# Feed-forward entry from the undivided state, with the reciprocal roots applied to each up product

### What does this kernel compute?

```python
def rms_norm_2(x, g):
    y = xf * lax.rsqrt(jnp.mean(xf * xf, axis=-1, keepdims=True) + NORM_EPS)
    return (y * g.astype(jnp.float32)).astype(x.dtype)

def conv_ffn(x, w_up, w_conv, w_down):       # w_up 1024 x 5632, w_conv 3 taps, w_down 2816 x 1024
    h = causal_dwconv(x @ w_up, w_conv)
    gate, up = jnp.split(h, 2, axis=-1)
    return (jax.nn.silu(gate) * up) @ w_down

for l in range(2):
    ...
    x = x + rms_norm_2(mix, norm_mix_post[l])
    f = conv_ffn(rms_norm_2(x, norm_ffn_pre[l]), ffn_up[l], ffn_conv_w[l], ffn_down[l])
    x = x + rms_norm_2(f, norm_ffn_post[l])
```

### What was edited?

The state is turned by a plain transpose as it is, half a tile at a time as it becomes ready. The diagonal of reciprocal roots is still built; a matmul of ones with it, after the first up product, gives a row of the roots on all partitions, and VectorE copies it to `rstd_row`. VectorE multiplies each up product by this row as it leaves the banks, into `ff_in`, and taps are taken from there. The root of tile 1 is taken after the splits of the state, and the hidden chunk of piece n is formed in the step of piece n + 1 (the last one in its own step).

```diff
+            def turn_state(name):
+                banks = [free(name, n) for n in range(4)]
+                for t in range(TT):
+                    if t > 0:
+                        b = free("up_first")
+                        for _ in range(3):
+                            pe.matmul(m.ps[:, b, :], m.c("ones"), m.c("iota"), start=True, stop=True)
+                    for c in range(KC):
+                        if c == 0:
+                            signalled(pe, l, "x_half", t + 1)
+                        if c == KC // 2:
+                            signalled(pe, l, "x_ready", 2 + t + 1)
+                        cols = slice(c % 2 * SEQ + t * P, c % 2 * SEQ + (t + 1) * P)
+                        mm = pe.transpose(m.ps[:, banks[c // 2], cols], m.x_tok[:, t, c * P:(c + 1) * P], m.c("ident"))
+                        if t == TT - 1 and c % 2:
+                            mm.then_inc(filled[banks[c // 2]], 1)
+
+            def row_of_roots(name, first):
+                b = free(name)
+                for t in range(TT):
+                    signalled(pe, l, "scaled", first + t + 1)
+                    mm = pe.matmul(m.ps[:, b, t * P:(t + 1) * P], m.c("ones"), scale_eye[:, t, :], start=True, stop=True)
+                mm.then_inc(filled[b], 1)
...
-            turn("turn_ffn", 2)
+            turn_state("turn_ffn")
...
                         entry_product([free("up_first", j) for j in range(2)], i, lambda k, j: (j * KC + k) * P, KC)
+                        row_of_roots("ffn_row", 2)
...
             load_roots()
-            for t in range(TT):
-                root_of_sum("out", (t,))
-                root_of_halves(2, t)
+            root_of_sum("out", (0,))
+            root_of_halves(2, 0)
+            root_of_sum("out", (1,))
             for c in range(KC):
...
+            root_of_halves(2, 1)
             split_piece(PIECE_FFN + 1)
             split_piece(PIECE_FFN + 2)
...
                     if n == 0:
-                        for j in range(2):
-                            await_filled(act, l, "up_first", j)
+                        await_drained(act, l, "up_first", 1)
                     else:
-                        await_filled(act, l, "up", n)
+                        await_drained(act, l, "up", n)
...
-                        ins = act.activation(ff[:, n % 2, j, :], m.ps[:, b, at:at + SEQ], ACT.Copy,
+                        ins = act.activation(ff[:, n % 2, j, :], ff_in[:, n % 2, j, :], ACT.Copy,
...
-            for t in range(TT):
-                post_norm("out", 2 + t, 1, (t,), halves=True)
-                scales(4 - 1 + t, (t,))
+            post_norm("out", 2, 1, (0,), halves=True)
+            add_eps(0)
+            scales(3, (0,))
+            post_norm("out", 3, 1, (1,), halves=True)
             for c in range(KC):
...
+            add_eps(1)
+            scales(4, (1,))
+            b = await_filled(dve, l, "ffn_row")
+            dve.tensor_copy(rstd_row[:, :], m.ps[:, b, 0:SEQ]).then_inc(drained[b], 1)
+            dve.drain()
             split_low(PIECE_FFN + 1)
             split_low(PIECE_FFN + 2)
+
+            def scaled_in(n):
+                row = rstd_row[:, :].rearrange("p (o t) -> p o t", o=1).to_broadcast([P, 2, SEQ])
+                if n == 0:
+                    b, b_next = (await_filled(dve, l, "up_first", j) for j in range(2))
+                    dve.tensor_tensor(ff_in[:, 0, :, :], m.ps[:, b:b + 2, 0:SEQ], row, ALU.mult).then_inc(drained[b], 1)
+                    dve.drain().then_inc(drained[b_next], 1)
+                else:
+                    b = await_filled(dve, l, "up", n)
+                    dve.tensor_tensor(ff_in[:, n % 2, :, :], two(m.ps[:, b, :]), row, ALU.mult)
+                    dve.drain().then_inc(drained[b], 1)
...
                 if kind == "up":
+                    scaled_in(n)
+                    if n > 0:
+                        hidden(n - 1)
                     signalled(dve, l, "tap_scaled", n + 1)
                     for back in (1, 2):
...
-                                x, m.ps[:, b, at:at + SEQ - back],
+                                x, ff_in[:, n % 2, j, 0:SEQ - back],
...
-                if kind == "up":
+                if kind == "up" and n == FF - 1:
                     hidden(n)
```

More of the change, by code:

```diff
@@ L2556, in _units @@
         use(("up_first", j), 3 + j)
+    use(("ffn_row", 0), 5)
     for i in range(1, FF):
@@ L2660, in layers_part @@
         hid_lo = ffn.enter_context(nc.sbuf_tensor("hid_lo", [P, 4, SEQ], F32R))
+        ff_in = ffn.enter_context(nc.sbuf_tensor("ff_in", [P, 2, 2, SEQ], F32))
     slices = sb("slices", [P, len(KEPT), 2, SEQ])
@@ L2671, in layers_part @@
     ret_sq = sb("ret_sq", [P, 2, SEQ])
+    rstd_row = sb("rstd_row", [P, SEQ])
     s_ = {n: slices[:, i, :, :] for i, n in enumerate(KEPT)}
@@ L2715, in two @@
         return x.rearrange("p (c t) -> p c t", c=2)
[L2717 to L2721, removed]
     def raw_uses(s):
@@ L2798, in turn @@
                 banks = [free(name, n) for n in range(4)]
-                for _ in range(0 if first > 0 else 3 if l > 0 else 2):
+                for _ in range(3 if l > 0 else 2):
                     pe.matmul(m.ps[:, banks[0], :], m.c("ones"), m.c("iota"), start=True, stop=True)
                 for t in range(TT):
[L2803 to L2806, removed]
                     signalled(pe, l, "scaled", first + t + 1)
@@ L3142, in layers_scalar @@
                     if n == 0:
-                        for j in range(2):
-                            await_filled(act, l, "up_first", j)
+                        await_drained(act, l, "up_first", 1)
                     else:
-                        await_filled(act, l, "up", n)
+                        await_drained(act, l, "up", n)
                     if n >= 2:
                         signalled(act, l, "hid_done", n - 1)
-                    for j, (b, at) in enumerate(up_halves(n)):
-                        ins = act.activation(ff[:, n % 2, j, :], m.ps[:, b, at:at + SEQ], ACT.Copy,
+                    for j in range(2):
+                        ins = act.activation(ff[:, n % 2, j, :], ff_in[:, n % 2, j, :], ACT.Copy,
                                              scale=ff_taps[:, 2, j * FF + n:j * FF + n + 1])
@@ L3196, in post_norm, with add_eps @@
                         dve.drain().then_inc(S["x_ready" if c else "x_half"], 1)
-                    signalled(dve, l, "half_squared", t + 1)
-                    dve.tensor_scalar(ss[:, 0, t, 0:1], ss[:, 0, t, 0:1], m.c("eps"), None, ALU.add)
-                    dve.drain().then_inc(S["half_eps"], 1)
+            def add_eps(t):
+                signalled(dve, l, "half_squared", t + 1)
+                dve.tensor_scalar(ss[:, 0, t, 0:1], ss[:, 0, t, 0:1], m.c("eps"), None, ALU.add)
+                dve.drain().then_inc(S["half_eps"], 1)
             def split_y(c):
@@ L3387, in layers_vector @@
                 if kind == "up":
+                    scaled_in(n)
+                    if n > 0:
+                        hidden(n - 1)
                     signalled(dve, l, "tap_scaled", n + 1)
                     for back in (1, 2):
-                        for j, (b, at) in enumerate(up_halves(n)):
+                        for j in range(2):
                             x = ff[:, n % 2, j, back:]
-                            ins = dve.scalar_tensor_tensor(
-                                x, m.ps[:, b, at:at + SEQ - back],
+                            dve.scalar_tensor_tensor(
+                                x, ff_in[:, n % 2, j, 0:SEQ - back],
                                 ff_taps[:, 2 - back, j * FF + n:j * FF + n + 1], x, ALU.mult, ALU.add)
-                            if back == 2 and (n == 0 or j == 1):
-                                ins.then_inc(drained[b], 1)
                         dve.drain()
```

### What does the profiler show before the change?

The page is one execution under the profiler, slowest core; times in us unless marked ns, Lnnn a source line. Parts: engine busy times, 40 slices in busy tenths (PEclk is TensorE's granted clock), DMA queues, the critical chain, the costliest instruction groups (busy, mean ns, idle before and its releaser), DMA issues.

```text
span 1355.0 us, 22776 instructions
## 1 busy us (share of the span) xinstructions
PE 1160.0 (86%) x9669; PEld 919.5 (68%) x9669; DVE 737.7 (54%) x1120; ACT 487.1 (36%) x657; POOL 2.6 (0%) x11
## 2 busy tenths in 40 slices
PE   7999989997657366564739999999999999999998
PEld 6998778973213121221314998999998998999997
DVE  5487655852101010010104898877777899877776
ACT  4543435330000000000004546644446556644444
POOL 0000000000000000000000000000000000000000
PEclk9999999998878697788869999999999999999999
DMA  8842225999999999999999646566655436566650
GB/s 270 281 149 63 65 80 210 342 405 416 426 427 424 428 427 424 429 426 427 426 419 361 212 149 179 160 201 186 187 156 179 156 127 181 172 189 187 187 156 31
DMA packets 180986, 349.52 MB, mean 258 GB/s; under 512 B 8140, under 2 KB 154737, under 8 KB 167954
## 3 DMA queue, kind: packets, MB, share of 16 engines
q1 hardware_dynamic: 180394, 347.40, 70.6%
q10 hardware_dynamic: 488, 0.62, 0.2%
HBM read 346.93 MB, written 3.43 MB: 259 GB/s over the span
## 4 chain that ended last, share of the span: by engine, by line
PE 66%; DMA 17%; DVE 3%; issue 2%; SPq 1%; ACT 1%; DVEq 1%; ACTq 0%
PE ps L2868 25%; PE ps L2904 12%; DMA expert_ring<-in_w_expert_up 7%; PE ps L2058 6%; DMA expert_top<-in_w_expert_up 4%; PE ps L2089 4%; DMA expert_early<-in_w_expert_up 2%; DMA expert_ring<-in_w_expert_gate 2%; PE ps L225 2%; PE ps L2046 2%; PE ps L1708 2%; PE ps L2103 2%; PE ps L254 2%; PE ps L2880 2%; PE ps L2842 2%
## 5 line engine op out<-in xcount | busy, mean ns | idle before, releaser
L3216 DVE TENSOR_TENSOR w_lo<-expert_early,w_hi 128x2048 fp32r<-128x2048 f32 x80 | 182.8, 2291 | 25.7 <-ACT w_hi L3010 22.9
L2058 PE MATMUL ps<-expert_ring,w_slot 128*32 128x512 f32 x640 | 113.6, 712 | 96.7 <-DMA expert_ring<-in_w_expert_gate 40.9
L2131 DVE TENSOR_TENSOR hT<-ps,hT 128x512 f32<-128x512 f32 x8 | 8.5, 1068 | 340.9 <-PE ps L2058 340.9
L3010 ACT ACTIVATE w_hi<-expert_early 128x2048 fp32r<-128x2048 f32 x80 | 153.0, 1918 | 56.5 <-PE ps L2904 34.1
L2058 PEld LDWEIGHTS ps<-expert_ring,w_slot 128*32 128x32 f32 x640 | 30.3, 129 | 159.5 <-issue 159.5
L2868 PE MATMUL ps<-x_hi,w_hi 128*128 128x256 f32 x960 | 134.2, 282 | 0.0
L2868 PE MATMUL ps<-x_hi,w_lo 128*128 128x256 f32 x960 | 134.1, 282 | 0.0
L2868 PE MATMUL ps<-x_lo,w_hi 128*128 128x256 f32 x960 | 132.3, 280 | 0.0
L2868 PEld LDWEIGHTS ps<-x_hi,w_hi 128*128 128x128 f32 x960 | 122.9, 188 | 3.8 <-issue 1.6
L2868 PEld LDWEIGHTS ps<-x_hi,w_lo 128*128 128x128 f32 x960 | 123.0, 190 | 0.0
L2868 PEld LDWEIGHTS ps<-x_lo,w_hi 128*128 128x128 f32 x960 | 121.0, 188 | 0.0
(11 more groups left out here) (531 smaller groups left out, 2095.5 us busy)
## 6 DMA issues: line engine op xcount, KB each, us to landing
expert_ring<-in_w_expert_gate SPq DMA_DIRECT2D x22, 2048.0 KB, 29.4
expert_ring<-in_w_expert_up SPq DMA_DIRECT2D x18, 2048.0 KB, 29.3
expert_early<-in_ffn_up SPq DMA_DIRECT2D x36, 1024.0 KB, 6.0
expert_ring<-in_w_expert_down SPq DMA_DIRECT2D x14, 2048.0 KB, 29.8
w_slot<-in_w_in SPq DMA_DIRECT2D x26, 1024.0 KB, 5.5
expert_early<-in_w_in SPq DMA_DIRECT2D x20, 1024.0 KB, 5.5
expert_early<-in_ffn_down SPq DMA_DIRECT2D x18, 1024.0 KB, 4.9
expert_early<-in_w_expert_gate SPq DMA_DIRECT2D x6, 2048.0 KB, 26.9
```

The source lines that it names most:

```text
L2058: mm = pe.matmul(m.ps[rows_of(e), b, :], x_quad[:, k, rows_of(e)], w[e][:, k, :], start=(k == 0), stop=(k == KC - 1))
L3010: act.activation(w_hi[:, half_slot(l, i), :], raw_slot(m, i), ACT.Copy).then_inc(S["w_hi"], 1)
L3216: dve.tensor_tensor(w_lo[:, s, :], raw_slot(m, i), w_hi[:, s, :].bitcast(F32), ALU.subtract).then_inc(S["w_lo"], 1)
```

### What were the times without the change?

| | |
|---|---|
| time, median of 3 | 1358.11 us (1356.71 to 1358.75) |
| profiled execution | 1356.83 us, its span 1355.0 us |
| mean granted TensorE clock | 0.939 |
| busy over the span | TensorE 1160.0 us (86%), VectorE 737.7 us (54%), ScalarE 487.1 us (36%) |
| feed-forward loop of layer 2, 1174 to 1343 us | TensorE 169.0, VectorE 127.4, ScalarE 81.2 us of 169 |

### What was expected?

TensorE was taken to set the pace; per layer -0.5 us at the entry, +1.4 and +0.6 us of waits in the loop make +1.5, about +3 us for two layers: 1360.8 us, 8 in 10 between 1356.5 and 1364.0.

### What happened to the run time?

Change in run time: +0.33%.

The changed kernel took 1362.63 us (median of 7, 1360.55 to 1365.52), the kernel before beside it 1358.57 us (median of 7). The ratio is 1.0033, 95% interval 1.0021 to 1.0044: slower by 0.3%. The profiled execution took 1360.55 us, its span is 1358.8 us, the mean granted clock 0.937.

What follows compares the result with a forecast made beforehand.

Steps and rivals of the forecast that it cites:

- The entry's gain: Feed-forward entry: transposes wait only for the state, 16 matmul records a tile become 8; about 2.4 us gained a layer.
- What the entry gives back at once: Feed-forward entry: row of roots on TensorE, 0.5 us, and a wait of the second up product, 1.2 us.
- The first down product's wait: Feed-forward loop: VectorE's step of 6.1 us falls behind over four up products, so TensorE waits 1.4 us for the hidden chunk.
- The last down product's wait: Loop end: multiply and hidden chunk before the taps take 1.4 us against 0.8 us of slack; 0.6 us of wait.
- The sum: One layer: -0.5 + 1.4 + 0.6 = +1.5 us; two layers about +3 us.
- The strongest way to the other side: VectorE meets the first down product, the entry keeps 2 us a layer: about 1355 us; faster by over 0.2% had 0.10.
- the moved hidden chunks: Loop: first hidden chunk comes after the next piece's multiply and one more split, near 1186.2 us, with TensorE there at 1184.9.

### Why was the prediction right?

The main cause of the slowdown: VectorE has to multiply every up product (128x512, 0.69 us) before any tap is taken, so hidden chunks come later than the down products that need them; and the root of tile 1, taken late at the entry, holds up the second up product and starts VectorE's loop later still. Four kernels separate the parts: the new entry and the new loop each by itself, and the new entry without the late root, with the old and with the new loop. In all but the new loop by itself the up products are not divided by their roots. In two layers, counted in the traces, the early turning of the state gives 5.0 us; the late root and its row take 3.9 us; the new loop takes 3.6 us; and 1.8 us more is lost only where both are there. That makes the 4.25 us. In device times: new entry with the old loop 1357.04 us, old entry with the new loop 1361.63 us, both 1362.63 us, none 1358.6 us.

Point by point:

- **The entry's gain, forecast as 2.4 us a layer, was 2.5.** The forecast said that the transposes would wait only for the state, that a tile's 16 matmul records would become 8, and that TensorE's 0.68 us wait would go. The first up product now starts 4.50 us after tile 0's first transpose, before it was 7.01 us; with the late root and the row left out and the old loop, each layer was 2.49 us shorter, so nothing else hid in it. The terms that the forecast named (0.68, half of 2.05, half of 1.95 us) add up to 2.7 us and not to the 2.4 us it wrote: a record's length reaches over the start of the next, and from start to start the transposes saved 0.91 and 0.77 us and the stretch between them 0.83 us. Eight transposes took 0.88 us from the first to what followed (1157.38 to 1158.26 us), the eight fp32 matmuls before took 1.79 us (1155.62 to 1157.41 us). The Trainium skill, page "TensorE: Matmul & The Clock Gate", section "Terms", calls transpose mode 4 times faster for fp32, without saying than what; against plain fp32 matmuls of the same shape the trace shows 2.0 times, and the measurement decides.
- **What the entry gives back at once, forecast as 0.5 us for the row and 1.2 us of wait, was 1.8 us.** The second up product's end, counted from tile 0's first transpose, moved from 18.42 to 17.72 us: 0.7 us is left of the 2.5. The wait for `w_hi` is listed with 0.76 us, a shorter one for `w_lo` comes behind it in the same product, which takes 6.13 us instead of 5.68. The forecast wrote 0.5 us as what is left, though its own terms (2.4 less 0.5 and 1.2) leave the 0.7 that was measured.
- **The first down product's wait, forecast as 1.4 us, was 1.1 and 1.2 us by the profile and 1.35 us by the clock, and that the number fits is partly luck.** Counted from tile 0's first transpose, this product's start moved, in layer 2, from 0.70 us ahead of the old one to 0.64 us behind. Part of the reason held: the step of VectorE was forecast with 6.1 us against TensorE's 5.7 and is 6.2 us (the multiplies of pieces 1 and 2 start at 1179.19 and 1185.41 us), and four up products follow one another before the first down product. But the forecast let VectorE's loop start when it did before. Two shifts that it did not count nearly cancel: in layer 2, from the first matmul that turns tile 0 to VectorE's first multiply of an up product, it is 15.41 us with the old entry and the new loop, 13.21 us with the early entry and no late root, and 15.89 us in the changed kernel. Without the late root, and with the new loop kept, the wait is 0.35 us.
- **The last down product's wait, forecast as 0.6 us, is the term that was mis-sized: with what follows from it, it cost 1.5 us in layer 1 and 1.3 us in layer 2.** The forecast took a slack of 0.8 us and 1.4 us of work put before the taps, as if VectorE were free when the last up product was there. It was not. The rows of the kernel before, the end of the last up product (the start of the down product) and the taps after it:

```profile
1337.65 1.09 PE L2904 MATMUL ps<-w_hi,hid_hi 128*128 128x512 f32 x4
...
1337.85 0.84 ACT L3150 ACTIVATE ff<-ps,ff_taps 128x256 f32<-128x256 f32 x2 [2.42 <-PE ps L2868]
...
1338.72 1.82 DVE L3392 SCALAR_TENSOR_TENSOR ff<-ps,ff_taps,ff 128x255 f32<-128x255 f32 x4 [0.16 <-ACT ff L3150]
```

  ScalarE began its tap 0.20 us after the product's end. In the changed kernel VectorE meets piece 20 in time (its multiply at 1334.67 us, after 1.36 us of idle time), but the step takes it 6.30 us against 5.67 us of TensorE, and it comes to piece 21 0.6 us late: the multiply began 0.83 us after the product's end (1340.14 to 1340.97 us). The last chunk then came 6.65 us after the up product instead of 4.77, 1.9 us later, and in layer 2 the down product began 1.12 us later; 0.19 us more is lost behind its start (to the end of the span 11.76 us before, 11.95 us after). In layer 1 it began 1.41 us later, 0.35 us of it from VectorE's idle time without a releaser (0.54 us instead of 0.19), and 0.06 us is lost behind.
- **The sum, forecast as 1.5 us a layer and 3 us in all, was 2.1 and 4.25 us in the traces, 4.1 us between the medians.** With the entry's 0.7 us in place of the 0.5 the forecast's own terms give 1.3 us a layer, so the last wait accounts for the whole 0.8 us by which they fall short. The forecast of 1360.8 us was 1.8 us low: 1.25 us by this sum, mostly the last wait, and the rest mainly because 3 us on the 1358.11 us of the kernel before would have been 1361.1, and because that kernel's median, with more runs, was 1358.57. The strongest way to the other side, VectorE meeting the first down product and the entry keeping its 2 us, would have needed the late root to cost nothing; without it the kernel with the new loop took 1356.77 us.
- **That the moved hidden chunks cost something was half right.** They lengthen the path of the last chunk, as forecast, but with them in their old place the kernel was no faster, 1363.95 us, and its layers in the trace were 1.4 us longer together: VectorE then sits idle for 1.01 us in each step until ScalarE's tap is there, and the last wait is 1.72 us.

In the traces the new loop costs 3.55 us with the old entry, 3.58 us with the early one that has no late root, and 5.36 us with the late root (4.25 and 1.11); between the medians, each less that of the kernel before beside it, it is 3.05, 2.74 and 5.60 us, so the part that needs both the loop and the late root is 1.8 us by the traces and 2.5 to 2.9 us by the medians. The first two agree only in their sum: with the old entry the first down product starts as early as before and the loss is nearly all at the last one, with the early entry 0.5 us a layer is lost at the first one. What the idle times of 0.43 and 0.54 us without a releaser in VectorE are due to stays open. They lie ahead of the last wait in both layers of the kernel with the old entry and the new loop, and in layer 1 of the changed kernel; without them the loop's own part there would be some 0.3 us a layer lower. Whether another place of the late root would keep more of the entry's 2.5 us was not tried.

### What carries over to other kernels?

Work taken off an entry and put into a loop is paid in every step; that TensorE hides it on average (VectorE busy 140.9 of 169 us here, TensorE 167.8) says nothing of the places where the slack is short, which are the run of steps before the first consumer and the last step before the last one. So lay the steps of the second engine beside those of the first, with the lag that each run of steps leaves, and look at both ends of the loop. And an operation that leaves TensorE's path at an entry still has a place in another engine's queue: ask what it now stands in front of.

### What did the runs show of the hardware?

- The time from start to start tells more than the listed idle time: a TensorE wait of 0.95 us moved the next product by 1.12 us, one of 1.18 us moved it by 1.34 us, since the modelled end of the matmuls before lies after the point where the next ones could have started (groups of 1.09 to 1.10 us follow one another every 0.93 us); and the first group after a wait took 1.17 to 1.20 us instead of 1.10 us.
- ScalarE's tap of 128x256 took 503 ns out of SBUF (`ff_in`) and 471 ns out of the banks, at the same shape; VectorE's taps of 128x255 and 128x254 took the same from both, 479 and 478 ns.
